# The opening of a projection phase: weights of the values landed in place, tables set on chip, modulation parts loaded first

### What is the reference?

```python
shift, scale, gate = jnp.split(jax.nn.silu(c) @ w_ada + b_ada, 3, axis=-1)
h = rmsnorm(x, norm_gain) * (1 + scale[:, None]) + shift[:, None]
...
qa, ka, va, za, qb, fb, ib, zb, ga, gb = jnp.split(h @ w_in, cuts, axis=-1)
...
f = lbh + (1.0 - lbh) * jax.nn.sigmoid(fb.astype(jnp.float32).reshape(n, t, B_HEADS, B_F_HEAD))
q_h = jax.nn.silu(qb.astype(jnp.float32)).reshape(n, t, B_HEADS, B_F_HEAD)
i_h = ib.astype(jnp.float32).reshape(n, t, B_HEADS, B_I_HEAD)
o_b, s_new = hgrn2_recurrence(q_h, 1.0 - f, i_h, jnp.log(f), hgrn_state)
...
y = x + gate[:, None] * (merged @ w_o)
```

### What does the change do?

The values' weights land contiguously in a buffer that later holds their low parts (2 KB for each packet instead of 1 KB), and their low parts are written over them. The tables of ones and eps are no longer loaded but set by VectorE; ScalarE waits for c alone. Loads are issued in another order: the first two modulation parts ahead of the values' weights, the next two ahead of their second half, the small tables of validity and limits last. The values' copies are done inside the high and low parts of chunk 0. Squares have two buffers, and are issued at other places. There are four early halves instead of three, four buffers for the values' way out instead of two, the mean square of chunk 2 comes after block 2 instead of block 1, and the limits (`lb`) are worked out at block 13 instead of ahead of block 0. The diff, cut to its core:

```diff
-    begun_after = {2 * i - 2 if i == 3 else 2 * i - 3: i for i in range(2, NH)}
-    EARLY = 3
+    begun_after = {2 * i - 2 if i < 4 else 2 * i - 3: i for i in range(2, NH)}
+
+    squares_after = {3: 4, 4: 5, 7: 6, 9: 7}
+    EARLY, PARTS_IN = 4, 3
+
+    LIMITS_AT = VALUES - 4
...
-        x_sq = early("x_sq", [P, KD, HC])
+        x_sq = [early("x_sq0", [P, KD, HC])]
         sb = Place(nc, "project_", t["rest"])
         w_gate = [nc.alloc_sbuf_tensor_at(f"project_w_gate{i}", [P, KD, CH], F32, offset=t["rest"] + 4 * KD * CH * i) for i in range(2)]
-        v_hi, v_lo = sb("v_hi", [P, KD, CH], F32R), sb("v_lo", [P, KD, CH], F32R)
+        v_hi = sb("v_hi", [P, KD, CH], F32R)
+        v_raw = nc.alloc_sbuf_tensor_at("project_v_raw", [P, KD, CH], F32, offset=sb.at)
+        v_lo = sb("v_lo", [P, KD, CH], F32R)
...
-        v_out = parts_sb[0:2]
+        v_out = parts_sb
...
-        ones_raw = sb("ones_raw", [P, P])[:, :]
-        FIRST_SMALL = ((c_sb[:, :, :], "cT"), (ones_d[:, :], "ones_d"), (t["eps"][:, :], "eps"), (t["ident"][:, :], "ident"))
-        LATER_SMALL = ((b_sb[:, :], "b_ada"), (gain_sb[:, :], "norm_gain"), (ones_raw, "ones_h"), (t["gains"][:, :], "qk_gain"), (lb2[:, :, :], "lb"))
+        ones_raw = sb("ones_raw", [P, P])
+        x_sq.append(nc.alloc_sbuf_tensor_at("project_x_sq1", [P, KD, HC], F32, offset=sb.at))
+        out = [sb(f"out{i}", [P, FC]) for i in range(4)]
+        MOD_SMALL = ((b_sb[:, :], "b_ada"), (gain_sb[:, :], "norm_gain"))
+        LATER_SMALL = ((t["gains"][:, :], "qk_gain"), (lb2[:, :, :], "lb"))
...
-        v_raw_half = [before_h[i][:, :, HC + CH:HC + CH + CH // 2] for i in range(2)]
-        v_raw = [v_raw_half[k // 4][:, 2 * (k % 4):2 * (k % 4) + 2, :] for k in range(KD)]
...
-            sp.dma_start(v_raw_half[half], dr["w_i"][:, k, :].rearrange("p k (a c) -> p (k a) c", a=2)).then_inc(v_raw_in[half], 16)
+            sp.dma_start(v_raw[:, k, :], dr["w_i"][:, k, :]).then_inc(v_raw_in[half], 16)
...
+            load_ada(sp, 1)
+            for dst, src in MOD_SMALL:
+                sp.dma_start(dst, dr[src]).then_inc(mod_small, 16)
             load_values(sp, 0)
-            load_ada(sp, 1)
-            for dst, src in LATER_SMALL:
-                sp.dma_start(dst, dr[src]).then_inc(later_small, 16)
             load_x(sp, 1)
+            load_ada(sp, 2)
+            load_ada(sp, 3)
+            load_values(sp, 1)
+            load_x(sp, 2)
             for e in range(2):
                 for f in range(2):
                     sp.dma_start(valid_raw[e][P // 2 * f:P // 2 * (f + 1), :], dr["valid"][e::2]).then_inc(valid_in, 16)
-            load_ada(sp, 2)
-            load_values(sp, 1)
-            load_ada(sp, 3)
-            for i in range(2, 5):
-                load_x(sp, i)
+            for dst, src in LATER_SMALL:
+                sp.dma_start(dst, dr[src]).then_inc(later_small, 16)
             for b in range(VALUES):
-                if b - 1 in begun_after and begun_after[b - 1] + 3 < NH:
-                    load_x(sp, begun_after[b - 1] + 3)
+                if b in (1, 2):
+                    load_x(sp, b + 2)
+                if b - 2 in begun_after and begun_after[b - 2] + 3 < NH:
+                    load_x(sp, begun_after[b - 2] + 3)
                 if VALUES - 4 <= b < VALUES - 1:
                     load_tile(sp, b - VALUES + 4)
                 store_values(sp, b)
...
-            pe.wait_ge(first_small, 16 * len(FIRST_SMALL))
-            mean_square(pe, 0)
             pe.wait_ge(s["silu_done"], 1)
             ada_part(pe, 0)
+            pe.wait_ge(s["consts_set"], 6)
+            mean_square(pe, 0)
             pe.wait_ge(s["select_set"], 1)
             ada(pe, 0)
             ada_part(pe, 1)
             ada(pe, 1)
             values(pe, 0, range(4))
+            ada_part(pe, 2)
             mean_square(pe, 1)
-            ada_part(pe, 2)
             values(pe, 1, range(4))
             ada(pe, 2)
-            values(pe, 2, range(4))
             ada_part(pe, 3)
+            values(pe, 2, range(2))
             ada(pe, 3)
+            values(pe, 2, range(2, 4))
+            values(pe, 3, range(4))
...
-            wait(act, s["fold_done"], i)
-            act.activation(x_sq[:, :, :], x_sb[i % 3][:, :, :], ACT.Square).then_inc(s["sq_done"], 1)
+            wait(act, s["fold_done"], i - 1)
+            act.activation(x_sq[i % 2][:, :, :], x_sb[i % 3][:, :, :], ACT.Square).then_inc(s["sq_done"], 1)
...
+                if i == 0:
+                    values_high(act, k)
...
-            for dst, src in FIRST_SMALL:
-                act.dma_start(dst, dr[src]).then_inc(first_small, 16)
+            act.dma_start(c_sb[:, :, :], dr["cT"]).then_inc(c_in, 16)
+            act.dma_start(t["ident"][:, :], dr["ident"]).then_inc(ident_in, 16)
             act.preload_act_table_set("natural_log_exp_and_others")
-            act.wait_ge(first_small, 16 * len(FIRST_SMALL))
+            act.wait_ge(c_in, 16)
             act.wait_ge(s["zeroed"], 1)
             act.activation(c_act[:, :, 0:2], c_sb[:, :, :], ACT.Exp, scale=-1.0).then_inc(s["c_exp_done"], 1)
             square(act, 0)
+            copy_part(act, 0)
+            act.wait_ge(s["consts_set"], 6)
             root(act, 0)
-            copy_part(act, 0)
-            for k in range(4):
-                values_high(act, k)
             copy_part(act, 1)
+            high(act, 0, 0)
             square(act, 1)
-            high(act, 0, 0)
+            copy_part(act, 2)
             root(act, 1)
             high(act, 1, 0)
-            copy_part(act, 2)
-            for k in range(4, KD):
-                values_high(act, k)
             copy_part(act, 3)
             high(act, 0, 1)
+            high(act, 1, 1)
             square(act, 2)
-            high(act, 1, 1)
-            act.wait_ge(s["lb_diff_done"], 1)
-            act.activation(lb2[:, :, :], lb2[:, :, :], ACT.Exp).then_inc(s["lb_exp_done"], 1)
             for b in range(VALUES):
                 copy_values(act, b)
-                if b in (2, 3):
-                    square(act, b + 1)
+                if b == LIMITS_AT:
+                    act.wait_ge(s["lb_diff_done"], 1)
+                    act.activation(lb2[:, :, :], lb2[:, :, :], ACT.Exp).then_inc(s["lb_exp_done"], 1)
+                if b == 2:
+                    square(act, 3)
                 if b in begun_after:
                     i = begun_after[b]
                     root(act, i)
-                    if 3 < i < NH - 1:
-                        square(act, i + 1)
+                    if i > 4 and b in squares_after:
+                        square(act, squares_after[b])
                     high(act, i, 0)
                     high(act, i, 1)
+                if b in squares_after and not (b in begun_after and begun_after[b] > 4):
+                    square(act, squares_after[b])
                 if VALUES - 3 <= b:
...
+            if i == 1:
+                pool.wait_ge(s["lo_done"], lo_count(0, 3))
+            sq = x_sq[i % 2]
...
+                if i == 0:
+                    values_low(dve, k)
...
+            dve.memset(ones_d[:, :], 1.0 / D).then_inc(s["consts_set"], 1)
+            dve.memset(t["eps"][:, :], EPS).then_inc(s["consts_set"], 1)
+            for a in range(2):
+                for b in range(2):
+                    dve.memset(ones_raw[HD * a:HD * (a + 1), HD * b:HD * (b + 1)], 1.0 / HD if a == b else 0.0).then_inc(s["consts_set"], 1)
             dve.wait_ge(s["c_exp_done"], 1)
             c = c_act[:, :, 0:2]
             dve.tensor_scalar(c, c, 1.0, None, ALU.add).then_inc(s["steps"], 1)
             dve.reciprocal(c, c).then_inc(s["steps"], 1)
             dve.wait_ge(s["steps"], 2)
             dve.tensor_tensor(c, c, c_sb[:, :, :], ALU.mult).then_inc(s["silu_done"], 1)
+            dve.wait_ge(ident_in, 16)
             dve.tensor_reduce(select[:, :], t["ident"][:, :].rearrange("p (j w) -> p w j", w=W)[:, 0:2, :], AX.X, ALU.add) \
                .then_inc(s["select_set"], 1)
-            for k in range(4):
-                values_low(dve, k)
-            dve.wait_ge(later_small, 16 * len(LATER_SMALL))
-            dve.tensor_copy(t["ones_h"][:, :], ones_raw)
+            dve.wait_ge(s["consts_set"], 6)
+            dve.tensor_copy(t["ones_h"][:, :], ones_raw[:, :])
+            dve.wait_ge(mod_small, 16 * len(MOD_SMALL))
             modulation(dve, 0)
             scaled(dve, 0, 0)
             low(dve, 0, 0)
             scaled(dve, 1, 0)
             low(dve, 1, 0)
-            for k in range(4, KD):
-                values_low(dve, k)
             modulation(dve, 1)
             for i in range(2):
                 scaled(dve, i, 1)
                 low(dve, i, 1)
-            dve.tensor_scalar(t["gains"][:, 0:1], t["gains"][:, 0:1], -(HD ** -0.5), None, ALU.mult)
...
+            for b in range(VALUES):
+                if b in begun_after:
+                    for step in (scaled, low):
```

(47 more changed lines are left out.)

### What did one profiled run look like?

One profiled execution on the slowest core, in us unless ns is written; L12 is line 12 of the kernel. 1 busy time (PEld: TensorE's weight loads), 2 busy tenths in 40 slices (PEclk: granted clock), 3 DMA queues, 4 the chain that ended last, 5 costly groups with the idle time before them and its releaser, 6 DMA issues. The chain is left out here.

```text
span 790.6 us, 16060 instructions; the slowest of 8 cores (776.5 to 790.6 us)
## 1 busy us (share of the span) xinstructions
PE 716.7 (91%) x6483; PEld 647.2 (82%) x6483; DVE 361.0 (46%) x810; ACT 365.3 (46%) x738; POOL 165.3 (21%) x129
## 2 busy tenths in 40 slices
PE   0489989999999989999999997999998999789698
PEld 0257778699899989998888897988997888778697
DVE  0447658011011144437777632454554555445673
ACT  1336747221111445643554434656665666355550
POOL 0304552211110831332532310000000001000342
PEclk9888999999999879999999998999999999989889
DMA  7975431392114664762433226447677466686851
GB/s 213 263 229 141 135 112 43 130 295 85 60 67 137 209 204 148 206 191 63 141 86 101 61 85 180 141 128 206 171 190 205 121 188 170 199 254 199 263 198 56
DMA packets 102481, 124.00 MB, mean 157 GB/s; under 512 B 27000, under 2 KB 76472, under 8 KB 102152
## 3 DMA queue, kind: packets, MB, share of 16 engines
q1 hardware_dynamic: 101832, 122.84, 52.6%
q10 hardware_dynamic: 576, 0.14, 0.1%
HBM read 98.47 MB, written 24.48 MB: 156 GB/s over the span
## 5 line engine op out<-in xcount | busy, mean ns | idle before, releaser
L1667 PE MATMUL attention_u<-h_hi,w_hi 128*128 128x264 f32 (+3 forms) x416 | 131.6, 316 | 10.0 <-DVE w_lo L2138 6.4
L1668 PE MATMUL attention_u<-h_lo,w_hi 128*128 128x264 f32 (+3 forms) x416 | 125.7, 302 | 0.0
L1669 PE MATMUL attention_u<-h_hi,w_lo 128*128 128x264 f32 (+3 forms) x416 | 125.6, 302 | 0.0
L855 PE MATMUL hgrn_u<-h_hi,w_hi 128*128 128x344 f32 (+3 forms) x288 | 96.4, 335 | 0.0
L1667 PEld LDWEIGHTS attention_u<-h_hi,w_hi 128*128 128x128 f32 x416 | 80.6, 194 | 16.7 <-issue 13.9
L856 PE MATMUL hgrn_u<-h_lo,w_hi 128*128 128x344 f32 (+3 forms) x288 | 88.2, 306 | 0.0
L857 PE MATMUL hgrn_u<-h_hi,w_lo 128*128 128x344 f32 (+3 forms) x288 | 88.1, 306 | 0.0
L1668 PEld LDWEIGHTS attention_u<-h_lo,w_hi 128*128 128x128 f32 x416 | 80.9, 194 | 0.0
L1669 PEld LDWEIGHTS attention_u<-h_hi,w_lo 128*128 128x128 f32 x416 | 80.7, 194 | 0.0
L420 PE MATMUL project_acc<-h_hi,w_hi 128*128 128x416 f32 (+2 forms) x224 | 75.7, 338 | 0.0
L422 PE MATMUL project_acc<-h_hi,w_lo 128*128 128x416 f32 (+2 forms) x224 | 75.4, 337 | 0.0
(11 more groups left out here) (272 smaller groups left out, 1537.8 us busy)
## 6 DMA issues: line engine op xcount, KB each, us to landing
w_raw<-in_w_qkv SPq DMA_DIRECT2D x36, 512.0 KB, 4.9
project_x<-in_xT SPq DMA_DIRECT2D x8, 1032.0 KB, 8.3
project_before_h<-in_w_ada SPq DMA_DIRECT2D x4, 2048.0 KB, 19.7
w_raw<-in_w_g SPq DMA_DIRECT2D x16, 512.0 KB, 4.9
w_raw<-in_w_b SPq DMA_DIRECT2D x12, 512.0 KB, 4.4
scratch_i_rows<-project_parts SPq DMA_DIRECT2D x16, 256.0 KB, 3.2
project_w_gate<-in_w_ada SPq DMA_DIRECT2D x2, 2048.0 KB, 11.8
hgrn_past_v<-scratch_i_rows SPq DMA_DIRECT2D x16, 256.0 KB, 3.8
```

The source lines that it names most:

```text
L855: pe.matmul(to, w_hi[b][:, k, :], h_hi[:, k, c], start=(k == 0), stop=False)
L1667: pe.matmul(to, w_hi[b][:, k, :], h_hi[:, k, c], start=(k == 0), stop=False)
L1668: pe.matmul(to, w_hi[b][:, k, :], h_lo[:, k, c], start=False, stop=False)
L1669: mm = pe.matmul(to, w_lo[b][:, k, :], h_hi[:, k, c], start=False, stop=(k == KD - 1))
```

### How long did it take before?

| | us |
|---|---|
| median of 3 runs | 789.11 (786.44 to 789.82) |
| the profiled execution's own time | 792.34 |
| its span, slowest core (core 4) | 790.6 |
| spans of the 8 cores | 776.5 to 790.6 |
| busy on the slowest core: TensorE matmul | 716.7 |
| VectorE / ScalarE / GpSimd | 361.0 / 365.3 / 165.3 |

### What happened to the run time?

Run time went up by 0.58%.

| | kernel before | changed kernel |
|---|---|---|
| median (13 runs each, us) | 789.82 (786.44 to 794.4) | 794.34 (789.92 to 811.34) |
| span of the profiled execution | 790.6 | 792.3 |
| spans of the 8 cores | 776.5 to 790.6 | 776.1 to 792.3 |
| first value matmul, by core | 38.6 to 44.2 | 32.4 to 35.0 |
| wait of TensorE ahead of value block 4 | none listed on any core | 7.78 to 11.06 |

The changed kernel is slower: ratio 1.0058, 95% interval 1.0037 to 1.0080. The values' part ends about 4.9 us later on the median core, which is the size of the difference in the total (4.5 us). The start was won and something behind it lost more.

What follows compares the result with a forecast made beforehand. TensorE has the longest work in the projection's first 147 us but waits before 59 us; 7 us sooner there, plus 3 for matmuls, minus 3, plus 1 to 2, gives about 8 us: 781 us, range 775 to 787.

Steps and rivals of the forecast that it cites:

- The forecast sum: Projection's first 147 us: 7 sooner at 59 us, plus 3, minus 3, plus 1 to 2, about 8 us faster.
- 12 matmuls done ahead: TensorE before the last modulation part: 12 more matmuls are done there, worth 3 us.
- the first value matmul starts 6 to 8 us sooner: TensorE's start of the values: first value matmul at 30 to 33 us instead of 38.58 on the slowest core.
- the second halves of the channels begin about 4 us sooner: Second halves, started at 59.17 us: with 1 MB less ahead of the last modulation part, about 4 us sooner.
- the later mean square of chunk 2 makes a new wait of about 3 us ahead of block 4: Chunk 2's low parts: a half block (2.8 us) covers a chain of about 6 us, new wait about 3 us.
- the chain from sum to low parts: Chunk 2, from its mean square to its low parts: about 6 us, covered only by a half block of 2.8 us.
- later waits of 1.40 and 2.02 us shrink by 1 to 2 us: Later waits for chunks 4 and 5: squares issued sooner shrink them, 1 to 2 us in the sum.
- a microsecond won at the start of the projection reaches the end: TensorE is nearly full from about 59 us on, so a microsecond won before then should reach the kernel's end.
- The way to the other side: Start limited by transfers alone, chunk 2 stalls longer, later chunks slip behind value stores: 793 us; slower given 0.05.

### Why was the prediction wrong?

The main cause of the measured outcome: in the changed kernel ScalarE's root of chunk 2 stands behind the square of chunk 3, and that square waits for a load that is issued only after the first value block's copy. TensorE stands 7.78 to 11.06 us over the cores ahead of value block 4, and its next 12 matmuls run at 1.2 GHz, some 2.3 us more. On the slowest core, where the wait was 10.16 us, about 7.0 us of it are the late root; another 2.8 us are VectorE's scaling of chunk 2, which took 6.06 instead of 3.27 us, because the late square sets off GpSimd's fold of chunk 3 beside it. With the square moved behind the root and nothing else, the kernel took 782.85 us instead of 794.34. With only the later root and the later loads put into the kernel before, it became 1.2% slower than the kernel before (interval 0.96% to 1.44%).

The forecast sum was 10 us won at the start (7, and 3 for 12 matmuls done ahead), 3 lost ahead of block 4 and 1 to 2 won later, about 8 us faster. By the start of the same matmuls, medians over the cores, the changed kernel won 4.9 us (the 49th value matmul, the first behind four half blocks, at 60.5 against 65.4 us), lost 11.5 up to block 4 (84.6 against 78.0 us), and won 1.7 back up to the first weight tile: 4.9 us later. Step by step:

- That the first value matmul starts 6 to 8 us sooner, at 30 to 33 us: right on the median core, 32.9 against 39.6 us, and short of it on the slowest, 35.00 against 38.58. ScalarE was indeed free of the tables (it worked on c at 2.93 us instead of 16.29), and VectorE's scaling of chunk 0 took 1.68 instead of 3.79 us. But TensorE now does the first modulation part ahead of the mean square, and waited for that part's weights until 22.52 us on the slowest core.
- That the second halves of the channels begin about 4 us sooner: missed. They began at 60.5 us on the median core against 60.3, though with the 12 more matmuls done. The last modulation sums ran at 58.60 us on the slowest core against 55.38, and on the median core at about 55.4 against 56.5. Chunk 1's load was issued at 20.32 us with two modulation parts right behind it and took 22.0 us to land, where it had taken 9.4 us before, and the third part held TensorE for 7.17 us. The sum, besides, counted 7 us here where its own text had 4. So this term came out at half its size, but it is not what made the kernel slower: with the first loads in their old order the kernel took 792.61 us and kept the long wait.
- **That the later mean square of chunk 2 makes a new wait of about 3 us ahead of block 4: this is the step that failed.** The prediction counted the chain from sum to low parts, about 6 us, and half a block of cover for it. That chain was read well where nothing else stands in it: with the root first, block 4 starts 5.4 us after the sum is issued, and the wait is 0.38 to 1.93 us. It is 1.93 where the 12 matmuls of the half block run at full clock, and less where up to 9 of them start 0.43 us apart, after the 2.02 us that TensorE stands for the fold. What was missed is that the changed ScalarE program has the square of the next chunk ahead of this root, that this square waits for a transfer whose issue had moved behind a store, 7.24 us on the slowest core, and that its fold then runs beside the scaling, a slowing that the prediction knew from chunk 0. The measured wait was 7.78 to 11.06 us.
- That later waits of 1.40 and 2.02 us shrink by 1 to 2 us: they were gone, with TensorE full from 100 to 147 us on the slowest core. The 1.40 us was read for the wrong chunk: it stands ahead of block 6 and is for chunk 3, not 4; the 2.02 us is for chunk 5.
- That a microsecond won at the start of the projection reaches the end: in part. What is won or lost by block 4 reaches the end, but for shorter waits on the way: the changed kernel's first weight tile started 4.9 us later and the kernel took 4.5 us more. But of a win at the start a good part is used up before block 4. With the square of chunk 3 moved behind the root and the loads of chunks 3 and 4 issued ahead of the value stores, the 49th value matmul started 5.7 us sooner than in the kernel before and block 4 only 2.0; another 3.2 us came from shorter waits further on, and the kernel was 0.66% faster (interval 0.25% to 1.06%), about 5 us. Even with the long wait out, the change falls short of the 8 us forecast.
- The way to the other side that it gave, 793 us by a longer stall of chunk 2 and chunks slipping behind their value stores, is near to what happened; it was given too little weight.

### What carries over to other kernels?

When a step moves on one engine, read the whole in-order program around its new place: the question is not only what covers the chain, but what is in front of it in the same queue, and which transfer that neighbour waits for. A step that only prepares the next chunk belongs behind the step that someone waits for now; ask also what it sets off, since here its fold slowed the very scaling that TensorE waited for. Follow the transfer back too: a load placed behind a store in one issuing queue takes over the store's wait.

### What did the runs show of the hardware?

A wait of 10.16 us on TensorE cost more than itself: the granted clock was 0.50 for the 5.4 us behind it. But in the kernel whose only edit was the square moved behind the root, a wait of 2.02 us (for the fold of chunk 2) was also followed by slow matmuls on the slowest core, nine of them 0.43 us apart, before they came 0.235 us apart again; on two cores of that run, after waits of 2.00 and 2.01 us, they came 0.235 us apart from the second on. VectorE's scaling of one chunk, eight instructions, took 3.27 us by itself and 6.06 us with GpSimd's fold beside it. A transfer of 1,032 KB took 9.4 us to land in the kernel before, where the same queue issued only small ones for the next 7 us, and 22.0 us in the changed kernel, where two of 2,048 KB were issued right behind it; no run separates this from what was in flight ahead of it.
